# An encoder block's second feed-forward product by Strassen's seven products, and a separate order for the first seven steps

**Profile.** How to read it: one execution, slowest core, us unless ns; L and a number is a source line. 1 busy time by engine, 2 the same in 40 slices (tenths; PEclk the granted TensorE clock), 3 DMA queues, 4 the chain that set the end, 5 groups by cost and what they waited for, 6 DMA issues and landing times.

```text
span 2701.1 us, 48924 instructions; the slowest of 8 cores (2683.1 to 2701.1 us)
## 1 busy us (share of the span) xinstructions
PE 2574.6 (95%) x15788; PEld 1264.8 (47%) x15788; DVE 1326.3 (49%) x2471; ACT 1120.7 (41%) x2019; POOL 716.1 (27%) x939
## 2 busy tenths in 40 slices
PE   3668999999999999999999998899999999999998
PEld 2334555545555555555554543344444444444443
DVE  4665777776777777767666662112222222212222
ACT  3545666666566666666666554440000000000000
POOL 1222222222222222222222111114433333444433
PEclk8778999999999999999999999899999999999999
DMA  8754454554554554545444437883343434444341
GB/s 249 213 128 112 123 129 118 137 126 119 127 136 120 131 131 118 130 118 128 127 118 127 125 113 174 132 185 139 140 162 145 149 152 156 156 156 156 141 161 73
DMA packets 275146, 376.76 MB, mean 139 GB/s; under 512 B 140624, under 2 KB 206160, under 8 KB 265808
## 3 DMA queue, kind: packets, MB, share of 16 engines
q1 hardware_dynamic: 235184, 239.67, 29.2%
q0 software_dynamic: 23184, 42.22, 10.7%
q10 hardware_dynamic: 16528, 91.76, 9.2%
HBM read 216.54 MB, written 150.99 MB: 136 GB/s over the span
## 4 chain that ended last, share of the span: by engine, by line
PE 92%; DMA 2%; issue 2%; DVE 1%; ACT 1%; SPq 1%; POOL 0%; DVEq 0%; ACTq 0%; POOLq 0%
PE psum L545 33%; PE psum L485 32%; PE psum L470 8%; PE psum L390 4%; PE psum L399 4%; PE psum L365 4%; PE psum L412 2%; PE psum L422 2%; PE psum L378 1%; PE psum L380 1%; DMA hsc<-hst 1%; DMA wsf<-ws_s 1%; PE psum L435 1%; SPq L1082 1%; DVE sS L732 0%
## 5 line engine op out<-in xcount | busy, mean ns | idle before, releaser
L485 PE MATMUL psum<-x1T,w1q 128*128 128x512 bf16 x4096 | 940.3, 381 | 18.3 <-ACT rl L566 18.3
L545 PE MATMUL psum<-w2c,hT 128*128 128x512 bf16 x4096 | 884.2, 379 | 1.2 <-ACT rl L566 1.2
L545 PEld LDWEIGHTS psum<-w2c,hT 128*128 128x128 bf16 x4096 | 400.7, 98 | 484.7 <-issue 1.7
L485 PEld LDWEIGHTS psum<-x1T,w1q 128*128 128x128 bf16 x4096 | 381.7, 98 | 461.9 <-issue 52.4
L962 POOL TENSOR_SCALAR stats<-stats 128x1 f32<-128x1 f32 x320 | 84.8, 265 | 1514.9 <-ACT sgu_n L664 460.8
L566 ACT ACTIVATE rl<-psum 128x512 f32<-128x512 f32 x512 | 300.6, 591 | 393.7 <-PE psum L485 387.0
L699 ACT ACTIVATE x1r<-x1r,stats 128x1024 f32<-128x1024 f32 x62 | 77.1, 1243 | 785.0 <-DVE stats L931 785.0
L921 DVE SCALAR_TENSOR_TENSOR x1r<-psum,x1r 128x512 f32<-128x512 f32 x124 | 79.9, 686 | 592.6 <-PE psum L545 592.6
L586 ACT ACTIVATE pT<-sS 128x512 bf16<-128x512 f32 x380 | 230.9, 623 | 170.8 <-DVE sS L732 165.7
L732 DVE SCALAR_TENSOR_TENSOR sS<-psum,biasT 128x512 f32<-128x512 f32 x380 | 253.0, 680 | 99.0 <-PE psum L412 96.9
L470 PE MATMUL psum<-w_out_bf,mixT 128*128 128x512 bf16 x1024 | 254.3, 393 | 16.2 <-ACT mixT L654 16.2
(11 more groups left out here) (97 smaller groups left out, 1897.3 us busy)
## 6 DMA issues: line engine op xcount, KB each, us to landing
hsc<-hst SPq DMA_DIRECT2D x232, 256.0 KB, 2.2
hT<-hsc ACTq DMA_DIRECT2D x58, 1024.0 KB, 6.1
ybuf<-x SPq DMA_DIRECT2D x64, 512.0 KB, 3.7
x1s<-ybuf SPq DMA_DIRECT2D x64, 512.0 KB, 2.7
out<-x1r SPq DMA_DIRECT2D x31, 1024.0 KB, 3.9
x1r<-x1s ACTq DMA_DIRECT2D x29, 1024.0 KB, 5.2
xT<-xt POOLq DMA_DIRECT2D x64, 256.0 KB, 4.2
x1h<-ybuf POOLq DMA_DIRECT2D x64, 256.0 KB, 3.5
```

Source lines behind the costliest of these rows:

```text
L485: ins = e.matmul(psH[u % 2], lhsT=w1q[fc // 4][:, c, (fc % 4) * 128:(fc % 4 + 1) * 128], rhs=x1T[j % 2][:, c, :], start=(c == 0), stop=(c ...
L545: ins = e.matmul(psY[i % 2][s][z], lhsT=hT[i % 3][fc // 16][:, fc % 16, s * 128:(s + 1) * 128], rhs=w2c[fc // 4][:, fc % 4, z * 512:(z + 1 ...
```

**Starting point.**

- time, median of 3: 2698.5 us (2698.21 to 2704.45)
- profiled execution: time; span of the core shown: 2702.7 us; 2701.1 us
- TensorE matmul busy: 2574.6 us (95%)
- VectorE / ScalarE / GpSimd busy: 1326.3 / 1120.7 / 716.1 us
- chain that ended last: PE 92%, DMA 2%, DVE 1%, ACT 1%

**Task.**

```python
# x: (8, 8192, 1024) float32; one layer
proj = x @ w_in                                     # q 512 | k 128 | v 128 | u 512 | vg 512
attn = banded_window_attention(q, k, v, sink)       # |t-s| <= 128, 8 query heads, 2 kv heads, ALiBi, sink
sgu  = gelu(u) * (w_s @ layer_norm(gelu(vg)) + b_s) # per chunk of 128 positions, 8 channel groups
mix  = concat(rms_norm(attn), rms_norm(sgu)) @ w_out
x    = layer_norm(ALPHA * x + mix)
h    = square(relu(x @ w_ff1))                      # FF1: 1024 -> 4096
x    = layer_norm(ALPHA * x + h @ w_ff2)            # FF2: 4096 -> 1024
```

**Change tried.** FF2 multiplies a block of 256 tokens by 4096 features with 4096 by 1024 weights. Both are cut in quarters (128 tokens by 2048 features, 2048 features by 512 columns), and the four quarters of the result are formed from seven products of 16 matmuls each in place of eight. Five sums of activation quarters are made by VectorE for each block, one block ahead; seven forms of the weights (two quarters and five sums) are made once, during the last FF1 units, by ScalarE, VectorE and GpSimd from float32 staging buffers. The products reach the result by ten additions from PSUM per block (there were four). The activation buffers of FF2 are two in place of three, and the eight store buffers near the end of FF1 are gone: three serve all units.

The first seven steps, which have no FF1 units, get an order of their own on every engine, with the layer norm one step earlier and both halves of mixing in one step. FF1 units begin at step 7, and 48 steps (40 before) take seven units, the others eight; the number of units after the last step stays 80.

```diff
-T0 = 8
-THIN = 40
+TE = 7
+THIN = 48
+W2_AT = 10
+W2_EVERY = 4
...
+    w2_units = {U_TAIL + W2_AT + W2_EVERY * kc: kc for kc in range(16)}
```

TensorE's first steps:

```diff
+        for t in range(TE):
+            for ic in range(4):
+                q_part(t, ic)
+            kv(t)
+            if t >= 2:
+                mix_transpose(t - 2)
+            gu(t)
+            if t >= 1:
+                scores(t - 1, 2)
+            gv(t)
+            if t >= 2:
+                mix(t - 2, 0)
+                mix(t - 2, 1)
+            if t >= 1:
+                values(t - 1, 0)
+            scores(t, 0)
+            if t >= 1:
+                values(t - 1, 1)
+            spatial(t)
+            scores(t, 1)
```

TensorE in FF2; bank b stands for one of the eight PSUM banks:

```diff
+        def product(i, k, lhs, w, onto=False):
+            ps = bank((5 * i + k) % 8)
+            for kc in range(16):
+                ins = e.matmul(ps, lhsT=lhs[:, kc, :], rhs=w2s[kc][:, w, :], start=(kc == 0 and not onto),
+                               stop=(kc == 15), skip_group_check=onto)
+            ins.then_inc(y_mm, 1)
         for i in range(NI):
...
+            product(i, 0, lo[:, :, 0:128], W12m22)
+            e.wait_ge(hs_d, 5 * i + 1)
+            if i >= 2:
+                e.wait_ge(yadd_d, 10 * (i - 2) + 10)
+            product(i, 1, s5, W22)
+            product(i, 2, hi[:, :, 128:256], W21m11)
+            e.wait_ge(hs_d, 5 * i + 2)
+            if i >= 1:
+                e.wait_ge(yadd_d, 10 * (i - 1) + 2)
+            product(i, 3, s1, W11p22)
+            e.wait_ge(hs_d, 5 * i + 3)
+            e.wait_ge(yadd_d, 10 * i + 5)
+            product(i, 2, hi[:, :, 0:128], W21p22, onto=True)
+            e.wait_ge(hs_d, 5 * i + 4)
+            if i >= 1:
+                e.wait_ge(yadd_d, 10 * (i - 1) + 4)
+            product(i, 4, s2, W11)
+            e.wait_ge(hs_d, 5 * i + 5)
+            e.wait_ge(yadd_d, 10 * i + 6)
+            product(i, 3, lo[:, :, 128:256], W11p12, onto=True)
```

VectorE: its three weight sums, beside FF1's units, and the list of the five activation sums (128 x 2048 in bf16 each):

```diff
+        def w2_sums(kc):
+            st = w2st[kc % 2]
+            e.wait_ge(w2_in[kc % 2], 32 * (kc // 2 + 1))
+            wait_w2_place(e, kc)
+            for w, a, b, op in ((W11p22, st[:, 0, 0:512], st[:, 1, 512:1024], ALU.add),
+                                (W12m22, st[:, 0, 512:1024], st[:, 1, 512:1024], ALU.subtract),
+                                (W21m11, st[:, 1, 0:512], st[:, 0, 0:512], ALU.subtract)):
+                e.tensor_tensor(out=w2s[kc][:, w, :], in0=a, in1=b, op=op).then_inc(w2_dve, 1)
...
+            todo = ((s5, a11, a12, ALU.add), (s1, a11, a22, ALU.add), (a12, a12, a22, ALU.subtract),
+                    (s2, a21, a22, ALU.add), (a21, a21, a11, ALU.subtract))
...
+                e.tensor_tensor(out=o, in0=a, in1=b, op=op).then_inc(hs_d, 1)
```

VectorE in block i of FF2 (add and stats are an addition from PSUM and its statistics; h_sums(i + 1, a, b) runs entries a to b - 1 of the list for the next block):

```diff
+            e.wait_ge(y_mm, 7 * i + 1)
+            add(1, 0, 1, 1.0)
+            add(2, 0, 3, 1.0)
+            e.wait_ge(y_mm, 7 * i + 2)
+            add(3, 1, 1, 1.0)
+            add(4, 1, 0, -1.0)
+            e.wait_ge(y_mm, 7 * i + 3)
+            add(5, 2, 2, 1.0)
+            e.wait_ge(y_mm, 7 * i + 4)
+            add(6, 3, 0, 1.0)
+            stats(3, 0, 1)
+            if not last:
+                h_sums(i + 1, 0, 2)
+            e.wait_ge(y_mm, 7 * i + 5)
+            add(7, 2, 0, 1.0)
+            stats(7, 0, 0)
+            mean(0)
+            if not last:
+                h_sums(i + 1, 2, 4)
+                shift(0)
...
+            e.wait_ge(y_mm, 7 * i + 6)
+            add(8, 4, 2, 1.0)
+            add(9, 4, 3, -1.0)
+            if not last:
+                h_sums(i + 1, 4, 5)
+            stats(8, 1, 0)
+            e.wait_ge(y_mm, 7 * i + 7)
+            add(10, 3, 3, 1.0)
+            stats(10, 1, 1)
+            mean(1)
```

GpSimd's loads of the weights into the two staging buffers (its two sums follow each):

```diff
+        def w2_load(kc):
+            if kc >= 2:
+                e.wait_ge(w2_dve, 3 * (kc - 1))
+                e.wait_ge(w2_act, 2 * (kc - 1))
+                e.wait_ge(w2_pool, 2 * (kc - 1))
+            for z in range(2):
+                fc = kc + 16 * z
+                e.dma_start(out=w2st[kc % 2][:, z, :], in_=w_ff2[fc // 4][:, (fc % 4) * 1024:(fc % 4 + 1) * 1024]
+                            ).then_inc(w2_in[kc % 2], 16)
...
-        for k in range(32):
-            e.wait_ge(f_mm, max(1, NU - 72 + 2 * (k * 9 // 8)))
-            e.dma_start(out=w2c[k // 4][:, k % 4, :], in_=w_ff2[k // 4][:, (k % 4) * 1024:(k % 4 + 1) * 1024]
-                        ).then_inc(w2_in[k // 4], 16)
```

More of the change, by code:

```diff
@@ L163, in build_nc @@
     wsf = M.tile("wsf", F32, [D])
+    W11, W22, W11p22, W12m22, W21m11, W11p12, W21p22 = range(7)
     M.off = MIX0
[L167 to L172, removed]
+    w2s = M.tiles("w2s", BF16, [7, 512], 14)
+    SPARE = M.off
+    w2st = [M.tile("w2st0", F32, [2, D]), None]
     assert M.off <= MIX1
-    M.off = HX
-    hx = M.tiles("hx", BF16, [1024], 8)
+    M.off = MIX1
+    w2st[1] = M.tile("w2st1", F32, [2, D])
     M.off = W1OFF
-    hT[2] = M.tiles("hT2", BF16, [16, 256], 2)
-    x1r[1] = M.tile("x1r1", F32, [2, D])
-    x1r[2] = M.tile("x1r2", F32, [2, D])
-    M.off = MIX1
+    w2s.append(M.tile("w2s14", BF16, [7, 512]))
+    M.off = W1OFF + 2048
+    w2s.append(M.tile("w2s15", BF16, [7, 512]))
+    hT = []
+    M.off = W1OFF + 2 * 2048
+    hT.append(M.tiles("hT0", BF16, [16, 256], 2))
+    hT.append(M.tiles("hT1", BF16, [16, 256], 2))
+    x1r = [None, M.tile("x1r1", F32, [2, D]), M.tile("x1r2", F32, [2, D])]
+    M.off = X1T1 - 2048
+    x1r[0] = M.tile("x1r0", F32, [2, D])
+    hS = [[None] * 3, [None] * 3]
+    M.off = MIX1
+    hS[0][0] = M.tile("hS00", BF16, [16, 128])
+    hS[0][1] = M.tile("hS01", BF16, [16, 128])
+    M.off = SPARE
+    hS[0][2] = M.tile("hS02", BF16, [16, 128])
+    hS[1][0] = M.tile("hS10", BF16, [16, 128])
+    M.off = X1T1
+    hS[1][1] = M.tile("hS11", BF16, [16, 128])
+    hS[1][2] = M.tile("hS12", BF16, [16, 128])
+    M.off = X1T1 + 2048
     G2 = M.tile("G2", F32, [D])
     B2 = M.tile("B2", F32, [D])
+    assert M.off <= W1OFF
     psum = es.enter_context(nc.psum_tensor("psum", [128, 4096], F32))
@@ L250, in build_nc @@
     u0 = 0
-    for t in range(T0, STEPS):
+    for t in range(TE, STEPS):
         for s in range(8):
-            if u0 < NU and not (s == 0 and t < T0 + THIN):
+            if u0 < NU and not (s == 0 and t < TE + THIN):
                 unit_of[t, s] = u0
@@ L487, in unit @@
             ins.then_inc(f_mm, 1)
-        for t in range(STEPS):
+        for t in range(TE):
[18 more added lines that the diff above has]
+            scores(t, 1)
+        for t in range(TE, STEPS):
             if t < NB:
@@ new lines, in tensor @@
+        for i in range(NI):
+            lo, hi = hT[i % 2]
+            s5, s1, s2 = hS[i % 2]
+            for g in range(2):
+                e.wait_ge(hT_in[2 * (i % 2) + g], 16 * (i // 2 + 1))
+            if i == 0:
+                e.wait_ge(madd_d, 2 * NB)
+                e.wait_ge(w2_dve, 48)
+                e.wait_ge(w2_act, 32)
+                e.wait_ge(w2_pool, 32)
+            elif i == 1:
+                e.wait_ge(relu_a, NU)
+            else:
+                e.wait_ge(yadd_d, 10 * (i - 2) + 7)
+            product(i, 0, lo[:, :, 0:128], W12m22)
[18 more added lines that the diff above has]
+            product(i, 3, lo[:, :, 128:256], W11p12, onto=True)
@@ L604, in scalar, with queries @@
                 e.activation(out=esink, in_=esink, func=AF.Exp).then_inc(esink_a, 1)
-        for t in range(STEPS):
-            u = [unit_of.get((t, s)) for s in range(8)]
[L608 to L612, removed]
+        def queries(t):
+            e.wait_ge(q_mm, t + 1)
+            if t >= 2:
+                e.wait_ge(s_mm, n_s(t - 2, 2))
+            e.activation(out=qz[t % 2], in_=psA, func=AF.Copy).then_inc(qz_a, 1)
@@ new lines, in keys_values, with gelus @@
+        def keys_values(t):
+            e.wait_ge(kv_mm, t + 1)
+            e.activation(out=kT[t % 5], in_=psB[:, 0:128], func=AF.Copy).then_inc(k_ev, 1)
+            if t == 0:
+                e.wait_ge(c_dve, 3)
+            e.activation(out=vaug[:, t % 6, :, 0:64], in_=psB[:, 128:256].rearrange("p (g d) -> p g d", g=2),
+                         func=AF.Copy).then_inc(v_ev, 1)
+        def gelus(t):
+            warm(AF.Gelu, 2 * t + 2)
+            e.wait_ge(gv_mm, t + 1)
+            if t >= 1:
+                e.wait_ge(sg3_d, t)
+            e.activation(out=gu_sb, in_=psA, func=AF.Gelu).then_inc(gelu_u, 1)
+            if t >= 1:
+                e.wait_ge(vn_d, t)
+            e.activation(out=gv_sb, in_=psB, func=AF.Gelu).then_inc(gelu_v, 1)
+            warm(AF.Exp, 2 * t + 3)
@@ new lines, in attn_squares @@
+        def attn_squares(m):
+            e.wait_ge(attn_d, 2 * m + 2)
+            if 2 <= m < NPE + 2:
+                e.wait_ge(tr_mm, m - 1)
+            elif m >= NPE + 2:
+                e.wait_ge(mixT_in[2 * (m % 2)], 16 * ((m - 2 - NPE) // 2 + 1))
+            e.activation(out=attn_n[m % 2], in_=attn_f, func=AF.Square, accum_out=ssq_a[m % 2]).then_inc(sqa_a, 1)
+        for t in range(TE):
+            queries(t)
```

(209 more changed lines are left out.)

405 lines of the change are left out of this document (165 added, 240 removed).

**Effect.** The edit saved 3.6% of the run time.

The changed kernel takes 2602.9 us (median of 4, 2601.42 to 2607.18); the ratio to the kernel before, run beside it, is 0.964 with a 95% interval of 0.9622 to 0.9657. The profiled execution's slowest core, core 3 as before, has a span of 2601.9 us (2701.1 before): 99 us less. The forecast was 2565 us, 38 us lower. In some executions the cores of one die, or of both, show a lower granted clock and take longer, whatever the kernel; all times and ratios from here on are those of the other executions.

The account below looks back on a forecast made before the run. The second feed-forward product was taken as bound by TensorE's matmuls at full clock. Sum: 2698.5 - 110 (fewer matmuls) - 30 (first steps) + 7 (last FF1 units) = 2565 us, range 2530 to 2625.

Parts of the forecast that it names:

- FF2, forecast 110.5 us: Second feed-forward product: 3584 matmuls of 0.216 us in place of 4096 take 110.5 us off the path.
- VectorE inside 24.2 us per block: VectorE during the second feed-forward product: about 18 us of work per block, within the remaining 24.2 us, so no stall.
- The way to slower: GpSimd's passes double the bounded sums to 5.5 us; VectorE needs about 39 us a block, time near 3030 us; slower 0.06.
- The first steps, forecast 30 us gained: Start-up: five steps shorter by perhaps 4 us each, units in the eighth filling some 10 us idle: about 30 us.
- quicker steps would squeeze the weight loads: Start-up steps: less time for weight loads could cut the gain of about 30 us to 5 us.
- The last FF1 units, forecast 5 to 10 us lost: Stretch from 1660 to 1780 us: wider weight staging, sums on three engines and three store buffers may cost 5 to 10 us.

**Why the prediction was right in its range and wrong in one term.**

**FF2, forecast 110.5 us: right.** The main cause of the gain is the seven products in place of eight: FF2 has 3584 matmuls of 0.216 us in place of 4096, and the time from its first product to the end fell from 892.4 to 782.0 us, by 110.4 us, on each of the 8 cores. With the old first steps put back the kernel still took 0.9593 of the time before, about 110 us less; so this term is the whole gain and a little more.

**VectorE inside 24.2 us per block, forecast 18 us and no stall: right.** The five bf16 sums of 2048 elements took 1.22 us each, where an addition of 512 elements from PSUM took 0.685 us; VectorE worked 15.5 us per block, and TensorE never waited for it. The Trainium skill, page "VectorE: DVE Perf Modes", section "What auto-detection actually checks", states that tensor_tensor reaches the doubled rate when every tensor is 16-bit with step one; the trace agrees: a sum of 2048 bf16 elements took 1.22 us, VectorE's two-input operation on 1024 float32 elements in the steps' layer norm 1.28 us. The way to slower, GpSimd's passes doubling all five sums, did not happen. Of a block's five sums only one meets GpSimd's pass over 1024 float32 elements, and in 30 of 31 blocks that sum had started 0.26 us or more ahead of it: the sum took 1.22 us, and the pass, off the path, grew from 2.35 to 3.15 us on average. In the one block where the sum started 0.08 us behind the pass, the sum took 3.34 us. An estimate from that: had the sum come second in every block, VectorE would have needed 2.1 us more, 17.6 of 24.2 us, still no stall.

**The first steps, forecast 30 us gained: wrong, and this is the step that failed.** The forecast was five steps shorter by 4 us each and 10 us of idle time filled by units of the first feed-forward product in the eighth step: it took TensorE's idle time as room that an order made for these steps would fill. Measured, the new order lost 12.7 us: with the old one put back the ratio went from 0.964 to 0.9593, and the last block's query product came 12.7 us sooner. TensorE was idle for 118.8 of its first 300 us, 101.7 before (medians of the cores). There were two errors.

First, TensorE's idle time is the remainder of a loop of waits that the new order did not shorten. A step ran from the two gating products (gu and gv) over gelu to the mixing product, from there through VectorE's chain to the last exponential (13 us), and over the casts of FF1's weights and the copy of the next queries to the next gu product: 25.9 us a step, where the old order took 25.4 (medians of the cores). With the copies moved ahead of the casts TensorE's wait for them fell from 36.7 to 16.1 us on core 3, and its wait for gelu rose from 10.9 to 27.0, because the casts now held up the gelus; 6 us were won, nearly all in the one step that also casts output weights. With the casts given to GpSimd the steps took 28 us. With no casts on any engine (the DMA casts while it loads, the staging buffers gone too, on top of the queue order told below) they took 22.7 us and the kernel went from 0.9584 to 0.9512 of the time before. So the casts and staging of FF1's weights at the end of each step were part of the loop; what the casts cost apart from the waits for staging buffers stays open. Even without them TensorE's work is 15.3 of the 22.7 us: the loop, not that work, sets the step. The Trainium skill, page "Perfetto Trace Analysis", section "Tensor Engine Instruction (MATMUL, LD_WEIGHTS)", says that ScalarE, VectorE and GpSimd are strictly first-in first-out; the trace agrees, a query copy of 0.57 us, whose product was done at 151.1 us, started at 155.76, behind the casts begun at 152.92.

Second, units in the eighth step were to fill idle time and met a new wait. The first unit needs a transposed read of block 3, which stood in SyncE's queue behind four weight loads that took 20 us to be issued, each waiting for its staging buffer: TensorE was idle for 15 us, and from the seventh step's gu product to the eighth's it took 42.8 us, where the old order, with no unit in that step, took 25.0. The forecast said that quicker steps would squeeze the weight loads, and priced that at 25 us less gain, so that 5 us were left; the loads' place in the queue was not looked at. With the read put ahead of them, and nothing else changed, the first unit started at 202 in place of 218 us, TensorE was idle for 106.1 of its first 300 us (medians of the cores) and the ratio went to 0.9584, 15 us better: as much as the loss, but no gain. So this wait is about the whole loss, and the steps that did not get shorter are the missing gain. Gain came only when the casts and their staging left the loop as well.

**The last FF1 units, forecast 5 to 10 us lost: about nothing.** From the last query product to FF2's first product it is 226.1 us before and 228.0 us with the old first steps and the rest of the change. The cores lie between 219 and 238 us there, so a cost of 2 us isn't shown. The forecast priced wider weight loads, sums on three engines and three store buffers; what each of them cost is not told apart.

In sum: 2698.5 - 110.4 + 12.7 gives 2601 us, measured 2603. The least favourable sum of the forecast's own terms, 5 us gained at the start and 10 us lost in the last units, is 2593 us. The measured time lies above that, since a loss at the start was not thought possible; the range of 2530 to 2625 us held it by room that no term pays for, and that is luck.

**What to carry to other kernels.**

Here a saving of TensorE's work in a stretch where TensorE is never idle came through to the microsecond, because the engines that feed it stayed inside the new time; so price their sum per block. Idle time of TensorE in the start-up stretch was no such room: follow one step around its loop of waits, in each engine's own order, and count what stands in it. When a consumer is moved earlier, look at what stands ahead of its input in the queue that issues it, above all transfers that wait for a buffer.

**What the runs showed of the hardware that was not expected.**

Where one of VectorE's bf16 sums (two inputs in SBUF) met GpSimd's pass over 1024 float32 elements, the one that started first kept its time and the other waited. Two meetings on core 3 (start, us):

```profile
2012.82 1.22 DVE L1110 TENSOR_TENSOR hT<-hT 128x2048 bf16<-128x2048 bf16 x1
2013.09 3.17 POOL L1316 TENSOR_TENSOR x1r<-x1r,G 128x1024 f32<-128x1024 f32 x1 [1.81 <-ACT x1r L805]
...
2279.00 2.35 POOL L1316 TENSOR_TENSOR x1r<-x1r,G 128x1024 f32<-128x1024 f32 x1 [1.81 <-ACT x1r L805]
2279.08 3.34 DVE L1110 TENSOR_TENSOR hT<-hT 128x2048 bf16<-128x2048 bf16 x1
```

The second kind comes once on each of the 8 cores, among 160 sums. GpSimd's mean of 2.730 us (2.346 before) thus hides two kinds of pass: the 30 that met a sum already begun took 3.15 us on average, the other 32 took 2.35 us, though VectorE's additions from PSUM ran beside each of them, mostly for 1.1 us. GpSimd's root of one element per partition grew from 0.572 to 0.943 us on average, while VectorE's statistics stayed at 0.690 us (0.681). The Trainium skill, page "GPSIMD Engine Reference", section "1. Specifications", says that GpSimd shares its SBUF interfaces with VectorE and contends with VectorE's instructions that have two SBUF inputs; the trace agrees: the passes that came behind a sum were held up (3.15 us), those beside the additions, which have one input in PSUM, were not (2.35 us).

And loads cast by the DMA on GpSimd's queue cost these first steps less than staging buffers and casts on three engines: issuing one such load held GpSimd 0.58 us on average, while ScalarE's cast of a piece of that size takes 1.04 us and stands in the loop.
